# Routing of a mixture of experts: constants formed in the stage before, half blocks on partitions, one-hots without a row factor, the first gather within the routing stage

**Trace summary.** The page is one execution under the profiler, slowest core; times in us unless marked ns, Lnnn a source line. Parts: engine busy times, 40 slices in busy tenths (PEclk is TensorE's granted clock), DMA queues, the critical chain, the costliest instruction groups (busy, mean ns, idle before and its releaser), DMA issues. The chain is left out here.

```text
span 1679.0 us, 23114 instructions
## 1 busy us (share of the span) xinstructions
PE 1491.6 (89%) x8428; PEld 779.8 (46%) x8429; DVE 884.0 (53%) x2104; ACT 449.6 (27%) x917; POOL 229.6 (14%) x210
## 2 busy tenths in 40 slices
PE   4998999999999989998979989814999999999991
PEld 3764434555644457775546744412333333333330
DVE  2224469999999955444327716863233323333323
ACT  4113451321111144552335532210022222112221
POOL 0001001110000000001131610101122222222221
PEclk9999999999999999999989999956999999999995
DMA  9213112542434250007666266509999999999983
GB/s 353 71 51 90 52 51 76 175 142 78 138 134 143 83 206 1 1 1 324 248 230 246 66 198 195 191 17 335 386 377 381 381 380 379 385 387 379 380 304 88
DMA packets 136609, 340.08 MB, mean 203 GB/s; under 512 B 15777, under 2 KB 26297, under 8 KB 133882
## 3 DMA queue, kind: packets, MB, share of 16 engines
q1 hardware_dynamic: 114714, 234.74, 39.0%
q0 software_dynamic: 21792, 103.95, 17.6%
HBM read 288.35 MB, written 49.78 MB: 201 GB/s over the span
## 5 line engine op out<-in xcount | busy, mean ns | idle before, releaser
L2787 PE MATMUL banks<-arena 128*64 x1008 | 438.8, 595 | 5.0 <-issue 3.3
L2788 PE MATMUL banks<-arena 128*64 128x512 f32 x1008 | 438.9, 595 | 0.0
L1220 PE MATMUL banks<-arena 128*128 128x512 f32 (+2 forms) x896 | 346.5, 544 | 0.9 <-ACT arena L1349 0.9
L2787 PEld LDWEIGHTS banks<-arena 128*64 128x64 f32 x1008 | 136.7, 137 | 282.1 <-issue 282.1
L1506 DVE TENSOR_SCALAR_CACHE_REDUCE arena<-arena 128x384 uint8<-128x384 f32 (+3 forms) x224 | 246.0, 1142 | 3.4
L1220 PEld LDWEIGHTS banks<-arena 128*128 128x128 f32 x896 | 168.6, 191 | 167.6 <-issue 121.3
L2875 DVE TENSOR_TENSOR arena<-arena,banks 128x256 f32<-128x256 f32 x42 | 15.8, 417 | 262.9 <-PE banks L2788 262.9
L2788 PEld LDWEIGHTS banks<-arena 128*64 128x64 f32 x1008 | 136.7, 137 | 0.0
L2838 ACT ACT_TABLE_LOAD x20 | 25.7, 1283 | 281.1 <-PE banks L2788 243.7
L1781 DVE CUSTOM_DVE_ANT_0 arena<-banks,arena 128x512 f32<-128x512 f32 (+3 forms) x96 | 51.5, 575 | 78.8 <-PE banks L1716 78.7
L1739 PEld LDWEIGHTS banks<-arena 128*128 128x128 f32 x576 | 68.0, 192 | 23.5 <-ACT arena L1836 17.8
(11 more groups left out here) (442 smaller groups left out, 1969.8 us busy)
## 6 DMA issues: line engine op xcount, KB each, us to landing
arena<-in_w SPq DMA_DIRECT2D x63, 2048.0 KB, 23.1
arena<-in_ada_w SPq DMA_DIRECT2D x12, 2048.0 KB, 8.1
arena<-in_w_in SPq DMA_DIRECT2D x6, 2048.0 KB, 8.6
arena<-in_ada_final_w SPq DMA_DIRECT2D x4, 2048.0 KB, 8.1
arena<-in_x_prompt SPq DMA_DIRECT2D x4, 1024.0 KB, 8.6
arena<-in_x_prompt SPq DMA_DIRECT2D x8, 512.0 KB, 4.7
tmp_yslot<-arena POOLq DMA_DIRECT2D x8, 512.0 KB, 5.2
tmp_h<-arena POOLq DMA_DIRECT2D x8, 512.0 KB, 3.2
```

The source lines that it names most:

```text
L1220: ins = pe.matmul(ps[0:m, ring[n] % 2, 0:cols], lhs(a), rhs(a), start=(a == 0), stop=(a == KD - 1))
L2787: pe.matmul(ps[0:HP, bank, :], x[:, 0:HP], Wt[:, bass.ds(at, 1), off:off + width].rearrange("p o a -> p (o a)"), **kw)
L2788: return pe.matmul(ps[HP:P, bank, :], x[:, HP:P], Wt[:, u, off:off + width], **kw)
```

**Starting point.**

| what | value |
|---|---|
| time, median of 3 runs (range) | 1685.67 us (1681.84 to 1688.9) |
| profiled execution, its own time | 1680.76 us |
| its span | 1679.0 us |
| matrix engine busy | 1491.6 us, 89% |
| VectorE busy | 884.0 us, 53% |
| GpSimd busy | 229.6 us, 14% |
| granted clock of the matrix engine, mean | 0.951 |

**Reference program.**

```python
def _moe(h, w_group, b_group, w_er, b_er, w1, w3, w2):
    ...
    gp = jax.nn.softmax((xf @ w_group + b_group).astype(jnp.float32), axis=-1)
    g_w, g_sel = lax.top_k(gp, 1)
    elog = (xf @ w_er + b_er).astype(jnp.float32).reshape(N, N_GROUPS, EXPERTS_PER_GROUP)
    elog_g = jnp.take_along_axis(elog, g_sel[:, :, None], axis=1)[:, 0]
    e_w, e_sel = lax.top_k(jax.nn.softmax(elog_g, axis=-1), TOP_K_INNER)
    e_w = e_w / jnp.sum(e_w, axis=-1, keepdims=True)
    weights = g_w * e_w
    experts = g_sel * EXPERTS_PER_GROUP + e_sel
    return _expert_dispatch(xf, experts, weights, w1, w3, w2).reshape(B, T, D)

def _expert_dispatch(xf, experts, weights, w1, w3, w2):
    ...
    def run(args):
        xb, e = args
        return (jax.nn.silu(xb @ w1[e]) * (xb @ w3[e])) @ w2[e]
    ...
    contrib = yb[dest] * weights.reshape(-1)[order][:, None].astype(yb.dtype)
    return jnp.zeros((N, D), yb.dtype).at[tok_of_assign].add(contrib)
```

**Patch.** Constants of the routing are loaded and formed in the output projection, by a class that both stages use. The expert of each half block is found on partitions (one per half block) and turned to a row by a matmul. The one-hots lose the factor for gate rows, which are now worked out from the token numbers behind the product; the second choice's one-hots are made in two parts. The first block's tokens are gathered within the routing stage, as soon as the list of tokens is written. Its core:

```diff
+        self.s_tables = nc.alloc_semaphore("tables")
+        self.s_x = [nc.alloc_semaphore(f"tokens{b}") for b in range(2)]
...
+class RouteTables:
+    def __init__(self, ar):
+        o = RT_END
+        def new(*d, **kw):
+            nonlocal o
+            v = ar.view(o, *d, **kw)
+            o += (int(np.prod(d)) + 15) // 16 * 16
+            return v
+        self.bias, self.cst, self.tid = new(NR), new(256), new(NT)
+        self.pref, self.iota_b, self.iota_p = self.cst[:, 0:4], self.cst[:, 32:32 + NP], self.cst[:, 128:256]
+        self.thr, self.begin, self.even, self.third = new(RANKS), new(NP), new(8), new(10)
+        self.ends_b, self.negp, self.ones, self.onesr, self.groups = new(NP), new(1), new(P), new(NE), new(DB)
+        self.cmpc, self.cur, self.prv = new(NP, 10, p=1), new(NP, p=1), new(NP, p=1)
+        self.end = o
+        assert o <= O_HG, o
+    def load(self, sp, t, sem):
+        sp.dma_start(self.cst, t["k_route"].broadcast_to([P, 256])).then_inc(sem, 16)
+        sp.dma_start(self.bias[:, 0:4], t["b_group"].broadcast_to([P, 4])).then_inc(sem, 16)
+        sp.dma_start(self.bias[:, 4:NR], t["b_expert_router"].broadcast_to([P, NE])).then_inc(sem, 16)
+        sp.dma_start(self.tid, t["k_tid"]).then_inc(sem, 16)
+    def form(self, k, ve, ch):
+        tt, ts = ve.tensor_tensor, ve.tensor_scalar
+        iota_b, iota_p, cur, prv = self.iota_b, self.iota_p, self.cur, self.prv
+        ch.mark(ve.memset(self.ones, 1.0))
+        ch.mark(ve.memset(self.onesr, 1.0))
+        ve.wait_ge(k.s_tables, 64)
+        ch.mark(ts(self.thr, iota_p[:, 0:RANKS], float(HP), None, ALU.mult))
+        ch.mark(ts(self.begin, iota_b, 2.0, None, ALU.mult))
+        ch.mark(ts(self.even, iota_p[:, 1:9], 2.0, None, ALU.mult))
+        ch.mark(ts(self.groups, iota_p[:, 0:DB], float(DS), float(SEQ), ALU.mult, ALU.add))
+        ch.mark(ts(self.ends_b, iota_b, float(P), float(P), ALU.mult, ALU.add))
+        ch.mark(ts(self.negp, k.small[:, 9:10], -1.0, -float(T), ALU.mult, ALU.add))
+        ch.step(ts(self.third, iota_p[:, 1:11], 3.0, None, ALU.mult))
+        ch.step(tt(self.cmpc, iota_b[0:1, :].unsqueeze(2).broadcast_to([1, NP, 10]), self.third[0:1, :].unsqueeze(1).broadcast_to([1, NP, 10]), ALU.is_ge))
+        ch.step(ve.tensor_reduce(cur, self.cmpc, AX.X, ALU.add))
+        ch.step(ve.scalar_tensor_tensor(cur, cur, -3.0, iota_b[0:1, :], ALU.mult, ALU.add))
+        ch.step(ts(prv, cur, 0.0, 3.0, ALU.is_equal, ALU.mult))
+        ch.step(ve.scalar_tensor_tensor(prv, cur, -1.0, prv, ALU.add, ALU.add))
+        ch.step(tt(cur, cur, prv, ALU.subtract))
...
             load_part(0)
             load_part(1)
+            RouteTables(ar).load(sp, t, k.s_tables)
             for i in range(2, NT):
...
             ch.step(ve.scalar_tensor_tensor(sc[0:NS, 1, :], sc[0:NS, 1, :], 1.0, g2[0:NS, :], ALU.add, ALU.mult))
+            RouteTables(ar).form(k, ve, ch)
             for i in range(NT):
...
         @block.sync
         def _(sp):
-            sp.dma_start(cst, t["k_route"].broadcast_to([P, 256])).then_inc(s["c"], 16)
-            sp.dma_start(bias[:, 0:4], t["b_group"].broadcast_to([P, 4])).then_inc(s["c"], 16)
-            sp.dma_start(bias[:, 4:NR], t["b_expert_router"].broadcast_to([P, NE])).then_inc(s["c"], 16)
-            sp.dma_start(tid, t["k_tid"]).then_inc(s["c"], 16)
             sp.wait_ge(s["tables"], 1)
             for b in range(4):
                 sp.wait_ge(k.s_rows[b], 16 * ((NT + 1 - b % 2) // 2))
             load_expert(sp, k, 0)
+        @block.gpsimd
+        def _(po):
+            for b in range(2, 4):
+                po.wait_ge(k.s_rows[b], 16 * ((NT + 1 - b % 2) // 2))
+            po.wait_ge(s["tokc"], 1)
+            po.indirect_dma_start(X0, None, t["h2"], bass.IndirectOffsetOnAxis(ap=tok[:, 0:1], axis=0)).then_inc(k.s_x[0], 16)
 
...
-            for j in range(2):
-                pe.wait_ge(s["oh"], j + 1)
-                if j == 0:
-                    pe.wait_ge(s["a2"], 2)
-                for i in range(NT):
+            pe.wait_ge(s["own"], 1)
+            pe.matmul(ps[0:1, 3, 0:P], owner, k.ident, start=True, stop=True).then_inc(s["row"], 1)
+            pe.wait_ge(s["a2"], 2)
+            for m, (j, lo, hi) in enumerate(((0, 0, NT), (1, 0, HALF), (1, HALF, NT))):
+                pe.wait_ge(s["oh"], m + 1)
+                for i in range(lo, hi):
                     r = ROWS[i]
-                    ins = pe.matmul(ps[:, 2, 0:4 * NP], oh_place[j][0:r, i, :], oh_block[j][0:r, i, :, :].rearrange("p a b -> p (a b)"), start=(j == 0 and i == 0), stop=(j == 1 and i == NT - 1))
+                    ins = pe.matmul(ps[:, 2, 0:3 * NP], oh_place[j][0:r, i, :], oh_block[j][0:r, i, :, :].rearrange("p a b -> p (a b)"), start=(j == 0 and i == 0), stop=(j == 1 and i == NT - 1))
             ins.then_inc(s["tok"], 1)
 
...
-            ch.mark(ve.memset(ones, 1.0))
-            ch.mark(ve.memset(onesr, 1.0))
             ch.mark(ve.memset(Cs, 0.0))
             ch.mark(ve.memset(chf, 1.0))
-            ve.wait_ge(s["c"], 64)
             iota_e = iota_p[:, 0:NE]
-            ch.mark(ts(thr, iota_p[:, 0:RANKS], float(HP), None, ALU.mult))
-            ch.mark(ts(begin, iota_b, 2.0, None, ALU.mult))
-            ch.mark(ts(even, iota_p[:, 1:9], 2.0, None, ALU.mult))
-            ch.step(ts(third, iota_p[:, 1:11], 3.0, None, ALU.mult))
-            ch.step(tt(cmpc, iota_b[0:1, :].unsqueeze(2).broadcast_to([1, NP, 10]), third[0:1, :].unsqueeze(1).broadcast_to([1, NP, 10]), ALU.is_ge))
-            ch.step(ve.tensor_reduce(cur, cmpc, AX.X, ALU.add))
-            ch.step(ve.scalar_tensor_tensor(cur, cur, -3.0, iota_b[0:1, :], ALU.mult, ALU.add))
-            ch.step(ts(prv, cur, 0.0, 3.0, ALU.is_equal, ALU.mult))
-            ch.step(ve.scalar_tensor_tensor(prv, cur, -1.0, prv, ALU.add, ALU.add))
-            ch.step(tt(cur, cur, prv, ALU.subtract))
-            ch.mark(ts(ends_b, iota_b, float(P), float(P), ALU.mult, ALU.add))
-            ch.mark(ve.memset(mrow, 0.0))
-            assert o <= EX_END, o
-            ch.mark(ts(negp, k.small[:, 9:10], -1.0, -float(T), ALU.mult, ALU.add))
-            ch.step(tt(eg.rearrange("p a b -> p (a b)")[:, 0:DB], k.small[:, 10:18], iota_b[:, 1:1 + DB], ALU.mult))
-            ch.step(ve.tensor_reduce(mrow[:, NT - 1:NT], eg.rearrange("p a b -> p (a b)")[:, 0:DB], AX.X, ALU.add))
             ch.step(tt(lg, lg, bias.unsqueeze(1).broadcast_to([P, NT, NR]), ALU.add))
 
             def wide(v):
...
             ch.step(ve.tensor_reduce(base, cmpk, AX.X, ALU.add))
             ch.step(tt(ends, base, nb, ALU.add))
 
-            def halves(v):
-                return v[0:1, :].unsqueeze(1).broadcast_to([1, 2 * NP, NE])
-
-            slot = iota_p[0:1, 0:2 * NP].unsqueeze(2).broadcast_to([1, 2 * NP, NE])
-            ch.mark(tt(cmpe, slot, halves(base), ALU.is_ge))
-            ch.mark(tt(cmpf, halves(ends), slot, ALU.is_gt))
-            ch.step(ve.tensor_reduce(tot, nb[0:1, :], AX.X, ALU.add))
-            ch.mark(tt(cmpe, cmpe, cmpf, ALU.mult))
-            ch.step(ts(cmpp, begin[0:1, :], tot, None, ALU.is_lt))
+            at = k.small[:, 9:10]
+            ch.mark(ts(start, base, float(HP), None, ALU.mult))
+            ch.step(ts(own, base, at, None, ALU.is_le))
+            ch.mark(ve.tensor_reduce(tot, nb[0:1, :], AX.X, ALU.add))
+            ch.step(ve.scalar_tensor_tensor(own, ends, at, own, ALU.is_gt, ALU.mult))
+            ch.step(tt(own, own, iota_e, ALU.mult))
+            ch.mark(ts(cmpp, begin[0:1, :], tot, None, ALU.is_lt))
+            ve.tensor_reduce(owner, own, AX.X, ALU.add).then_inc(s["own"], 1)
+            ch.step(tt(rk, rk, start.unsqueeze(1).broadcast_to([P, NT, NE]), ALU.add))
             ch.mark(ve.tensor_reduce(tot, cmpp, AX.X, ALU.add))
-            ch.step(tt(cmpe, cmpe, halves(iota_e), ALU.mult))
+            def destinations(j, f):
+                ch.step(tt(pr, rk, f, ALU.mult))
+                ch.step(ve.tensor_reduce(df[j], pr, AX.X, ALU.add))
+            destinations(0, f1)
             ch.mark(ve.tensor_copy(used, tot))
-            ch.step(ve.tensor_reduce(bef, cmpe, AX.X, ALU.add))
+            ve.wait_ge(s["row"], 1)
+            ch.step(ve.tensor_copy(bef, ps[0:1, 3, 0:2 * NP]))
             first, second = (bef.rearrange("p (a b) -> p a b", b=2)[:, :, j] for j in range(2))
             ch.mark(ve.tensor_copy(be, second))
             ch.mark(tt(chf[:, 3:NP], second[:, 3:NP], second[:, 0:NP - 3], ALU.not_equal))
...
             ch.step(tt(same, same, cur, ALU.mult))
             ch.step(tt(low, same, prv, ALU.add))
             ve.sem_inc(s["tables"], 1)
+            def one_hots(j, lo, hi):
+                n = hi - lo
+                one = oh_block[j][:, lo:hi, 2, :]
+                ch.mark(tt(oh_place[j][:, lo:hi, :], iota_p.unsqueeze(1).broadcast_to([P, n, P]), place[:, j, lo:hi].unsqueeze(2).broadcast_to([P, n, P]), ALU.is_equal))
```

(91 more changed lines are left out.)

**Forecast.** VectorE alone was taken to pace routing, then the matrix engine the experts. Savings of 6.8, 3.5, about 4 and 4 us, together about 18, less 1 to 2 and 1, net about 15.5: 1670 us, range 1663 to 1678.

**After the run.** New time over old: 0.9934, so faster.

The changed kernel takes 1672.54 us (median of 4 runs, 1670.08 to 1674.66) against 1684.79 us before (4 runs): a ratio of 0.9934, with a 95% interval of 0.9908 to 0.996. The profiled execution's span falls from 1679.0 to 1668.3 us. Executions of one kernel differ by some microseconds ahead of the routing already, so what follows counts from one event in each trace, the first copy of the router's logits by VectorE, which is just ahead of the routing stage.

The account below looks back on a forecast made before the run.

Parts of the forecast that it names:

- The constants' 6.8 us and the output projection's 1 to 2 us: Constants leaving the routing stage save 6.8 of 7.1 us; formed in the output projection, they delay its first tile 1 to 2 us.
- Half blocks on partitions, 3.5 us: In routing, small operations on partitions replace five of 1.2 us: about 3.7 us instead of 7.2, 3.5 saved.
- About 4 us behind the tables, up to the end of the product of the one-hot matrices: Behind routing's tables, row products, five count operations and most of the final matmuls go: about 4 us saved.
- The gather no longer waits out the stage, 4 us saved: At routing's end, from last matmul to the first token gather's issue, 5.4 us become about 1.5, 4 saved.
- The gather lands 1 us later among the weights: The first gather meets the first expert weights on the DMA engines and may land 1 us later.
- An earlier first matmul arrives at the end almost whole: In the experts' stage the matrix engine is busy 39.84 of 40 us, so an earlier start should reach the end almost whole.
- The rival, that the first matmuls catch up with weights that start only 10 us earlier, with 1675 us: In the experts' stage, first matmuls catch up with weights starting only 10 us earlier; about 1675 us, chance a fifth.

**Why the prediction came close, and which of its steps failed.**

The main cause of the outcome: routing was one chain of VectorE operations between the output projection and the experts, and the change shortened it, so the first expert's weights were asked for 11.0 us earlier and the first matmuls came 14.6 us earlier, counted from the first copy of the router's logits, just ahead of the routing stage. Formed in the output projection, the constants are worth 6.1 us at the end (with them put back alone, the output projection's start to the last activation took 617.33 us instead of 611.24; 1680.56 us against 1672.54). Half blocks on partitions gave 4.0 us by the two traces, from the bias addition to the last table 22.87 us before and 18.83 after. The forecast was 1670 us in a range of 1663 to 1678; measured were 1672.54 us. Its net gain was 15.5 us; the medians give 12.3 us, and the two traces 10.4 us from the output projection's first VectorE operation to the last activation. The savings up to the gather's issue came to 16.4 us instead of about 18, and 4.8 us of them were lost behind it, where the forecast had put 1 us. The time lies in the range because the range is 15 us wide, not because every term held.

- **The constants' 6.8 us and the output projection's 1 to 2 us:** right. 6.97 us were saved in the stage. The output projection paid 1.0 us: from its first VectorE operation to the logits' copy it took 97.32 us, and 96.32 with the constants put back. VectorE waited 4.40 us for the loads and worked 2.5 us, mostly while it waited for matmuls anyway.
- **Half blocks on partitions, 3.5 us:** right, 4.0 us by the traces.
- **About 4 us behind the tables, up to the end of the product of the one-hot matrices:** a term mis-sized. It gave 1.1 us. VectorE did save 2.2 us there, and the last part of the product is half as long, but the product ran at half clock throughout: granted clock 0.50 (1.2 GHz), where before it reached 1.00 (2.4 GHz) by the product's second half. The product ended 3.6 us after the last one-hot, before 2.5 us. With the operand put back to 128 columns, in a single execution, the clock rose within the product and the list of tokens came 1.16 us earlier.
- **The gather no longer waits out the stage, 4 us saved:** right at the gather (4.2 us earlier relative to the product's end), wrong in what it is worth, as the wait of the stage's barrier for the gather stood at nothing in the forecast. GpSimd's drain at the stage's end lasted until the gather landed (7.71 us, before 0.04), all engines waited with it, and SyncE asked for the second expert's weights only at 1148.13 us. With the gather put back at the start of the experts' stage alone, the first activation came 3.5 us later and the last only 0.45 us later, counted from the logits' copy (1674.34 us). As the kernel stands, the early gather is worth next to nothing at the end. It is worth 3.3 us there when two matrices of the second expert's weights are asked for ahead of it (511.10 us from the logits' copy to the last activation, against 514.37 with the gather put back; in neither does the matrix engine wait for weights).
- **The gather lands 1 us later among the weights:** not so, 7.7 us against 7.65. The page "DMA: Bandwidth & Descriptors" of the Trainium skill, section SWDGE vs HWDGE vs iDMA, says that transfers issued by GpSimd and by SyncE sit in different queues of each DMA engine, which takes turns between them; the trace agrees as far as it goes: from 1141 to 1145 us the gather's queue moved 0.52 MB and the queue of the 2 MB loads issued before it 0.98 MB.
- **An earlier first matmul arrives at the end almost whole:** this step failed. The lead was 14.4 us at the sixteenth activation and 11.4 us at the last. The forecast read one window of a busy matrix engine (39.84 of 40 us) and took it for the limit; the DMA share of 1.04 in the same row was the other limit, and the lead of the weights shrank all through the stage. SyncE asks for weights ahead of their use and waits for a free place for them; that wait was down to 1.1 us in the last 80 us of blocks before the change. The held barrier then let the second expert's weights be asked for only 6.4 us earlier, against 11.8 us with the gather put back. With two matrices of the second expert asked for in the routing stage, nothing else changed, the loss was gone: 454.38 us from first to last activation instead of 457.33, no wait for weights, SyncE's waits for a free place back from 50.4 to 205.4 us (1671.03 us). With the gather put back, the hole in the transfers closed as well and the distance was 454.28 us. Where the gather stayed in the routing stage and no weights were asked for ahead, the loss stayed: 457.18 us with the constants put back, 456.56 us with 128 columns.
- **The rival, that the first matmuls catch up with weights that start only 10 us earlier, with 1675 us:** right in that the matrix engine came to wait for weights, though in the last five blocks and for 1.9 us in all, but the late start alone did not bring the loss. With two matrices of the second expert asked for ahead, the first expert's weights still started only 11.0 us earlier, and 14.2 us of lead at the first activation arrived whole at the last.

Over the 460 us from 1150 us on, the changed kernel's DMA engines moved 382 GB/s at a share of 1.04, as before the change. The page "DMA: Bandwidth & Descriptors" of the Trainium skill, section Where 436 GB/s comes from, puts the ceiling of one core's ports at 435 GB/s. The traces agree: no window of 5 us or longer read here passed 413 GB/s.

What stays open: the difference that two matrices of the second expert's weights asked for ahead make to the changed kernel is shown by the traces, not by the times, whose intervals overlap; and half blocks on partitions were not undone in a run, so their 4.0 us rest on the two traces. Why the clock rose with 128 columns and not with 96 is not shown.

**What to carry to other kernels.**

Where a stage is fed by a stream near its own limit, look at how the lead of the stream moves through the stage, by the waits of the engine that asks for it in several stretches, before passing an earlier start through to the end. An indirect transfer that GpSimd issues just ahead of a barrier can hold the barrier until it lands, here for 7.71 us, and with it the loads that other queues would issue behind it; ask for those first. Where the stream has little lead to spare, a start moved forward pays only if the requests that feed it move forward as much.

**What the runs showed of the hardware that was not expected.**

GpSimd's drain lasted as long as its indirect gather was under way (7.71 us in the changed kernel, 7.84 us with two matrices of weights asked for ahead, 0.04 us where none was outstanding). SyncE's drain took 0.13 us with its own 2 MB loads of weights still coming.

The matrix engine was busy with 96-column matmuls from 1127.84 to 1136.53 us, nearly without a break, at a granted clock of 0.50 to the end. Three more traces with 96 columns show the same. With 128 columns, in otherwise the same stage, the clock rose within the product, in one execution. At half clock the narrower operand saved nothing, as 19 matmul records ran in 3 us with either width, and the product of the one-hot matrices took 8.69 us with 96 columns against 7.54 with 128.
